# Two written-out loops of TensorE's program become loops in hardware, in a two-layer HGRN2/GLA decoder step

## The edit

In TensorE's program the Python loops over the later HGRN2 iterations and the later GLA iterations become hardware loops. `n` is then a register, so every count that a wait compares with is worked out in registers as the loop runs. TensorE's matmuls, their operands and their order stay the same, and no other engine's program is touched. The MLP stages of TensorE's program stay written out.

```diff
         hg_opening()
-        for n in range(1, HG_PAIRS):
+        with pe.Fori(1, HG_PAIRS) as n:
             hg_iteration(n)
         out_projection(HGO, lambda s: hg_step(HG_PAIRS, s, False, True), 1, hgo_ada)
...
         gl_iteration(0, False)
-        for n in range(1, GLA_HEADS):
+        with pe.Fori(1, GLA_HEADS) as n:
             gl_iteration(n, True)
         out_projection(GLO, lambda s: gl_step(GLA_HEADS, s, False, True), 4)
```

## What the kernel has to compute

```python
def trunk(x, c, s_hg, s_gla, w_ada, b_ada, ...):
    cs = jax.nn.silu(c)
    for l in range(DEPTH):                                   # DEPTH = 2
        mod = (cs @ w_ada[l] + b_ada[l])[:, None, :]
        sh1, sc1, g1, sh2, sc2, g2 = jnp.split(mod, 6, axis=-1)
        h = x * (1.0 + sc1) + sh1
        if l % N_MIXERS == 0:
            y, s = hgrn2_mixer(h, hg_w_in[j], ..., hg_w_out[j], s_hg[j])
        else:
            y, s = gla_mixer(h, gla_w_in[j], ..., gla_w_out[j], s_gla[j])
        x = layer_norm(ALPHA * x + (1.0 + g1) * y, ln_w[l, 0], ln_b[l, 0])
        h = x * (1.0 + sc2) + sh2
        y = jnp.square(jax.nn.relu(h @ w_up[l])) @ w_down[l]
        x = layer_norm(ALPHA * x + (1.0 + g2) * y, ln_w[l, 1], ln_b[l, 1])
```

## Where the time went without the edit

| | before |
|---|---|
| device time, median of 3 | 3204.96 us (3203.73 to 3212.64) |
| profiled execution, its own time | 3212.64 us |
| its span, first to last instruction | 3210.9 us |
| mean granted TensorE clock | 0.976 of full speed |
| TensorE matmuls busy | 3072.6 us (96%), 26,916 matmuls |
| VectorE / ScalarE / GpSimd busy | 54% / 41% / 10% |
| PE's share of the chain of waits that ended last | 87% |
| HBM traffic | 212 GB/s over the span |

### Its profile

One profiled execution on the slowest core, in us unless ns is written; L12 is line 12 of the kernel. 1 busy time (PEld: TensorE's weight loads), 2 busy tenths in 40 slices (PEclk: granted clock), 3 DMA queues, 4 the chain that ended last, 5 costly groups with the idle time before them and its releaser, 6 DMA issues.

```text
span 3210.9 us, 66713 instructions
## 1 busy us (share of the span) xinstructions
PE 3072.6 (96%) x26916; PEld 2861.5 (89%) x26916; DVE 1722.1 (54%) x2402; ACT 1302.9 (41%) x1691; POOL 305.3 (10%) x306
## 2 busy tenths in 40 slices
PE   6899999989999999999999899999989999999998
PEld 3689898878799999999998788987979999999997
DVE  2377776664544444444445566665464454454444
ACT  1355555552433333333333544444354343343433
POOL 0022211110200000000001201110130000000001
PEclk8899999999999999999999999999989999999998
DMA  9998787867777577676776665665435555555551
GB/s 346 318 297 260 244 254 253 262 223 248 271 250 257 191 246 233 212 248 212 235 249 214 209 228 160 195 228 179 145 117 166 165 165 167 166 166 165 165 167 66
DMA packets 541631, 685.58 MB, mean 214 GB/s; under 512 B 22225, under 2 KB 469257, under 8 KB 541065
## 3 DMA queue, kind: packets, MB, share of 16 engines
q1 hardware_dynamic: 484402, 625.43, 59.8%
q10 hardware_dynamic: 56960, 56.21, 5.3%
HBM read 650.88 MB, written 30.67 MB: 212 GB/s over the span
## 4 chain that ended last, share of the span: by engine, by line
PE 87%; DVE 4%; DMA 4%; ACT 3%; issue 2%; POOL 0%; ACTq 0%; SPq 0%; DVEq 0%; POOLq 0%
PE main L521 26%; PE main L523 25%; PE main L522 25%; PE bank L531 4%; DMA raw<-in_w_ada 2%; DMA gl_s<-in_state_gla 1%; PE bank L655 1%; DVE z L2028 1%; DVE hg_s L1906 1%; DVE a_lo L1645 1%; DVE w_lo L1640 0%; PE bank L549 0%; ACT w_hi L1155 0%; ACT ln_h L1166 0%; PE bank L1037 0%
## 5 line engine op out<-in xcount | busy, mean ns | idle before, releaser
L1640 DVE TENSOR_TENSOR w_lo<-raw,w_hi 128x1024 fp32r<-128x1024 f32 x804 | 991.8, 1235 | 1246.4 <-ACT w_hi L1155 1242.3
L1155 ACT ACTIVATE w_hi<-raw 128x1024 fp32r<-128x1024 f32 x804 | 850.0, 1059 | 1570.9 <-PE main L523 1500.0
L521 PE MATMUL main<-a_hi,w_hi 128*128 128x288 f32 x4336 | 1318.9, 304 | 38.1 <-DVE a_lo L1645 32.1
L523 PE MATMUL main<-a_hi,w_lo 128*128 128x288 f32 x4336 | 1287.4, 297 | 0.0
L522 PE MATMUL main<-a_lo,w_hi 128*128 128x288 f32 x4336 | 1286.4, 297 | 0.0
L521 PEld LDWEIGHTS main<-a_hi,w_hi 128*128 128x128 f32 x4336 | 823.8, 190 | 79.8 <-issue 43.3
L522 PEld LDWEIGHTS main<-a_lo,w_hi 128*128 128x128 f32 x4336 | 823.3, 190 | 4.4 <-issue 1.7
L523 PEld LDWEIGHTS main<-a_hi,w_lo 128*128 128x128 f32 x4336 | 822.9, 190 | 0.0
L521 PE MATMUL main<-act_hi,w_hi 128*128 128x288 f32 x2048 | 605.9, 296 | 0.0
L523 PE MATMUL main<-act_hi,w_lo 128*128 128x288 f32 x2048 | 604.9, 295 | 0.0
L522 PE MATMUL main<-act_lo,w_hi 128*128 128x288 f32 x2048 | 601.9, 294 | 0.0
(11 more groups left out here) (284 smaller groups left out, 1862.6 us busy)
## 6 DMA issues: line engine op xcount, KB each, us to landing
raw<-in_w_ada SPq DMA_DIRECT2D x384, 512.0 KB, 6.5
raw<-in_w_up SPq DMA_DIRECT2D x256, 512.0 KB, 3.8
raw<-in_w_down SPq DMA_DIRECT2D x256, 512.0 KB, 3.6
raw<-in_hg_w_in SPq DMA_DIRECT2D x128, 512.0 KB, 6.4
raw<-in_gla_w_in SPq DMA_DIRECT2D x100, 512.0 KB, 3.8
raw<-in_hg_w_out SPq DMA_DIRECT2D x32, 512.0 KB, 5.6
gl_s<-in_state_gla ACTq DMA_DIRECT2D x32, 512.0 KB, 6.3
out_new_gla_sample<-gl_s ACTq DMA_DIRECT2D x32, 512.0 KB, 4.9
```

What stands on the lines that cost most here:

```text
L521: mm(out, hi, x_hi[:, kb, :], start=kb == 0, stop=False)
L523: last = mm(out, lo, x_hi[:, kb, :], start=False, stop=kb == KB - 1)
L1155: F(w_hi[:, st.split_slot(g)].rearrange("p k n -> p (k n)"), raw[:, slot, :], ACT.Copy).then_inc(hi_ready, 1)
L1640: V.tensor_tensor(w_lo[:, s].rearrange("p k n -> p (k n)"), raw[:, slot, :], w_hi[:, s].rearrange("p k n -> p (k n)").bitcast(F32), ALU.su ...
```

## A guess before measuring

The prediction took TensorE to bound both stages. Jumps of 28 us and register work of 7 us made 35 us over 3205, or 3240; it took 3238 us for a little GLA slack, range 3212 to 3275.

## Timing with the edit

Change in run time: +0.91%.

| | before | after |
|---|---|---|
| device time, median | 3206.07 us (3203.73 to 3212.64) | 3236.16 us (3235.18 to 3237.02) |
| ratio | | 1.0091, 95% interval 1.0073 to 1.0108 |
| span of the profiled execution | 3210.9 us | 3237.3 us |
| mean granted TensorE clock | 0.976 | 0.974 |
| instruction DMAs of TensorE's queue (q8) | 212 | 231 |

The kernel became 30.1 us slower. Of either kernel the profiled execution is its slowest, that of before by more (3212.64 us; 3239.05 after), so the two spans differ by less (26.4 us) than the medians.

The account below looks back on a forecast made before the run.

Parts of the forecast that it names:

- What bounds the loops: HGRN2 and GLA stages: TensorE bounds both, busy 73.60 of 74.25 us and 105.11 of 107.0 us per iteration.
- The jump back has to fetch the loop's head: At each of 6 + 2 jumps: body of 1,700 to 2,000 weight loads and matmuls, fetched pieces of about 256 instructions.
- The price of a fetch: At each jump back: a fetch costs as much as a small load, the gate weights' landing of 5.0 to 5.2 us.
- The lead: At each jump back: half a gemm, 12 matmuls or about 1.6 us, is already handed to the array.
- Eight equal jumps: Ends of both loops: 6 HGRN2 and 2 GLA jumps at 3.5 us each, 28 us in all.
- 3.5 us per jump: At each jump back of both loops: fetch of 5.1 us less 1.6 us of work already handed over.
- Register work: Waits in both loop bodies: 37 and 29 ns per value, showing as about 0.7 us per iteration, 7 us in all.
- The places that the prediction counted on: A dozen or so per iteration where the array already waits for issue, 0.17 us each; only there register work shows.
- 74 ns of headroom per matmul: Loop bodies: estimated room per matmul that hides register work behind a full queue.
- The sum: Whole kernel: 28 us for jumps plus 7 us for register work, 35 us over 3205.
- The strongest way to the other side: At the jump: TensorE's queue covers a fetch of 2 us or so; under 1 us per jump, about 3210 us; 0.15 within 0.3%.

## Afterwards

### Why the prediction was right, and where its terms were not

The main cause of the 30.1 us is shown: the jump back of the HGRN2 loop waits for its target to be fetched again, and TensorE's clock falls behind the stall. With a prefetch hint as the only difference the kernel took 3209.05 us, 1.0005 of before; without it 3236.16 us, 1.0091. Six jumps cost 29 us there (17.85 of stalls, about 10 of slow clock, 1 not assigned); the GLA loop's two cost 1.2.

- **What bounds the loops.** The prediction held that TensorE bounds both stages, so that a stall of its instruction stream goes almost whole into the time. That holds in the HGRN2 stage (busy 73.60 of 74.25 us): every stall is in the iteration's time. In the GLA stage it does not: of 2.9 us of stalls 1.7 were given back, as waits for the recurrent states shrank. With the GLA loop alone the kernel took 3210.57 us, 1.0010 (1.0000 to 1.0020).
- **The jump back has to fetch the loop's head.** Right. With each iteration in a loop of one trip, so that no jump is taken, the kernel took 3205.98 us (0.9994); with as many taken jumps over a few instructions, 3207.0 us (0.9999). Each of the 26 long branches in these traces ended 1.33 to 1.54 us after one fetch's packet did. The Trainium skill, "Runtime: NRT & Kernel Launch", section "Instruction fetch mechanics", states that a taken branch out of the held window waits for a DMA fetch; the 4.0 us of the taken branch, against 83 ns of one that falls through, agree.
- **The price of a fetch, 5.1 us,** taken from the landing of a small load, was too high at most jumps: the branch took 4.0 to 4.5 us, once 6.1. It isn't a constant. With the jump moved to where the DMA engines were 1.10 busy the branch took 5.7 to 6.1 us, as the fetch started only 3.1 to 3.7 us behind it; with the jump moved to where they were 0.6 busy it took 3.75 to 4.6, with the start at 1.3 to 1.9. At the one jump of 6.1 us in the changed kernel the fetch started 3.45 us behind it.
- **The lead,** the 1.6 us of work already handed to the array at the jump, was right in the HGRN2 loop (1.7 us). The stall there was 2.5 to 2.9 us (once 4.6), where 3.5 were forecast. At the GLA loop's end the lead is 3.1 us, as longer matmuls stand in the queue, and the stalls are 1.3 and 1.6 us. Eight equal jumps were the wrong count: six dear ones and two nearly free.
- **The clock was left out.** Behind the HGRN2 stalls matmuls ran at half clock (0.53 in 3.47 us behind one), with 1.55 us lost each time and 2.4 behind the longest stall. The term of the sum that failed is "3.5 us per jump": it was 2.5 to 2.9 us of stall and 1.55 us of slow clock. The Trainium skill, "TensorE: Matmul & The Clock Gate", Part 1, states that an idle array drops to 1.2 GHz; the rise from 0.13 to 0.24 us per matmul behind the stalls agrees with that level.
- **Register work, 7 us,** was wrong. With all of it in place and the jumps hinted, six HGRN2 iterations took 445.0 us against 445.3, and the kernel 1.0005 of before, so the 32 to 37 ns per value are hidden. The places that the prediction counted on, where "the array" waits for issue 0.17 us each, are gaps between weight loads; the array itself stood 0.65 us in a whole iteration before, for VectorE. For the 74 ns of headroom per matmul that the prediction estimates no run has a row.
- **The sum** of 35 us met 30 partly by luck, as errors went both ways: 7 us too much for registers, 3 for the HGRN2 stalls (21 against 17.85) and 6 for the GLA jumps (7 against 1.2), and the clock's 10 us missing.
- **The strongest way to the other side,** a queue that covers the jump, was real but not at this place: at the three HGRN2 places tried it held 1.7 to 2.4 us of work, against a branch of 4 us. With the hint it came true in the GLA loop, where a lead of 3.1 us covered branches of 2.1 and 2.3.

### What to carry to other kernels

When a loop is bound by one engine and its body is long, its jump back is priced as the time of the taken branch, less the work already queued on the engine, plus what a fallen clock costs behind the stall, times the jumps taken; all three stand in a profile as the branch's duration, the gap named "issue", and the matmul pitch behind it. Hint the back edge before turning or unrolling the loop: here the hint gave back some 27 of the 30 us, while a jump moved to a place with more queued work gained nothing per jump (24 us for five, 29 for six), because the fetch started later where weight loads filled the DMA engines. Look also at loops that were not touched: in both kernels with the moved jump the later GLA loop lost another 5 us. Registers in the waits cost nothing measurable here, so the jump is what has to be looked at.

### What was not expected of the hardware

With a prefetch hint at the loop's head, TensorE's queue fetched no instructions at all through the HGRN2 loop. DMA queues between 243 and 688 us of the hinted kernel, which has no line for q8:

```profile
q1 hardware_dynamic: 64126, 100.77, 70.9%
q10 hardware_dynamic: 26635, 13.39, 10.3%
q14 instruction: 1, 0.01, 0.0%
```

The changed kernel in the same window, then the kernel before, and last the hinted one in its GLA loop (1984 to 2197 us):

```profile
q8 instruction: 52, 0.85, 0.8%
```

```profile
q8 instruction: 41, 0.67, 0.6%
```

```profile
q8 instruction: 17, 0.28, 0.5%
```

So the HGRN2 body, about 7 pieces of 16 KB, ran from TensorE's own store, while without the hint the jump fetched the head anew and streamed the whole body again, 52 pieces in 5.7 iterations. The GLA body was fetched in each iteration even with the hint, 17 pieces in two. "Instruction fetch mechanics" in the Trainium skill's "Runtime: NRT & Kernel Launch" states 128 KiB, or 2048 instructions, for TensorE. Between two closing branches the hinted trace has 1,774 instructions of TensorE in the HGRN2 loop, which agrees, and 2,029 in the GLA loop, which is just under the figure and yet was fetched; where its body begins within a piece may decide it, which no run tests. The same section speaks of a 2-page window, outside of which a taken branch has to fetch; the hinted run, which jumped back over about 7 pieces with no fetch in 445 us, shows otherwise.

The clock fell behind every stall of 2.0 us and more at a jump, and not behind those of 1.3 to 1.7 us where they stood alone. The single stall does not settle it: with the HGRN2 jump moved behind step 9 of the 16, two stalls of 1.3 us close together in the GLA loop were followed by 7 us at a clock of 0.51, and with it moved behind step 2 a pair of 1.3 and 1.7 us left the clock at 1.00.
